# Shifting the split weights and the stationary operands by two unused buffers

### What is the reference?

```python
D_MODEL, SEQ, DEPTH = 1024, 256, 2
FFN_DENSE, N_EXPERTS, TOP_K, FFN_EXPERT = 2816, 8, 2, 3584

def _swiglu(x, wg, wu, wd):
    return (jax.nn.silu(x @ wg) * (x @ wu)) @ wd

def _moe(x, router, wg, wu, wd):
    logits = (x @ router).astype(jnp.float32)
    top_val, top_idx = lax.top_k(logits, TOP_K)
    top_w = jax.nn.softmax(top_val, axis=-1)
    gate = jnp.sum(jax.nn.one_hot(top_idx, N_EXPERTS, dtype=jnp.float32) * top_w[..., None], axis=-2)
    y = jnp.zeros_like(x)
    for e in range(N_EXPERTS):
        y = y + gate[..., e:e + 1].astype(x.dtype) * _swiglu(x, wg[e], wu[e], wd[e])
    return y

# per layer: h = h + mixer(rmsnorm(h)); h = h + ffn(rmsnorm(h)), ffn = _swiglu (even) or _moe (odd)
```

### What does the change do?

Two buffers that nothing reads or writes are allocated, of 48 and 144 floats in each partition (192 and 576 bytes). All buffers behind the first move by 192 bytes, those behind the second by 768. By the change's own words the split weight slots then lie at 320 and the stationary operands at 736 modulo 4096 bytes; so they lay at 128 and 4064. `ring_a` stays where it was; `ring_b`, allocated last, moves by 768 bytes. `y_hi`, `y_lo`, `pick` and `pickT` move by 768 bytes too.

```diff
@@ -172,6 +172,7 @@
 
         ring_a = sbuf("ring_a", [RING1, 4096])
+        sbuf("pad_weights", [48])
         w_hi = sbuf("w_hi", [NQ, 1024], F32R)
         w_lo = sbuf("w_lo", [NQ, 1024], F32R)
         h = sbuf("h", [T, D])
@@ -181,6 +182,7 @@
         gate_of = sbuf("gate_of", [T, ITEMS])
         active = ctx.enter_context(nc.sbuf_tensor("active", [1, ITEMS + 1], I32))
         expert = ctx.enter_context(nc.sbuf_tensor("expert", [1, ITEMS], I32))
+        sbuf("pad_acts", [144])
         xn = sbuf("xn", [T, D])
         xt_hi = sbuf("xt_hi", [KC, S], F32R)
         xt_lo = sbuf("xt_lo", [KC, S], F32R)
```

### What did one profiled run look like?

One profiled execution on the slowest core, in us unless ns is written; L12 is line 12 of the kernel. 1 busy time (PEld: TensorE's weight loads), 2 busy tenths in 40 slices (PEclk: granted clock), 3 DMA queues, 4 the chain that ended last, 5 costly groups with the idle time before them and its releaser, 6 DMA issues.

```text
span 1556.6 us, 20148 instructions
## 1 busy us (share of the span) xinstructions
PE 1450.9 (93%) x7038; PEld 1202.4 (77%) x7039; DVE 1172.0 (75%) x1203; ACT 1009.5 (65%) x1155; POOL 12.9 (1%) x25
## 2 busy tenths in 40 slices
PE   6967999997777999999999999999999999999995
PEld 5755999987566788788788878878878887887884
DVE  4645444454534899899899899989989989988994
ACT  5433444444533677777777777777778777777773
POOL 1000000000000000000000000000000000000000
PEclk9988999998967899999999999999999999999998
DMA  9513445354416699899899899989989989998940
GB/s 338 184 54 108 176 163 206 119 182 143 149 55 231 232 369 366 288 369 369 322 337 369 326 336 364 357 299 369 356 302 373 366 322 333 370 362 295 370 163 27
DMA packets 176932, 420.91 MB, mean 270 GB/s; under 512 B 3664, under 2 KB 7760, under 8 KB 176896
## 3 DMA queue, kind: packets, MB, share of 16 engines
q1 hardware_dynamic: 175344, 415.40, 73.0%
q0 software_dynamic: 1552, 5.02, 1.0%
HBM read 419.36 MB, written 1.05 MB: 270 GB/s over the span
## 4 chain that ended last, share of the span: by engine, by line
PE 90%; DVE 4%; ACT 3%; issue 1%; DMA 0%; DVEq 0%; ACTq 0%
PE ps L1209 24%; PE ps L1211 24%; PE ps L1210 24%; PE ps L1368 3%; PE ps L1370 3%; PE ps L1369 3%; PE ps L1460 2%; PE ps L1491 2%; PE ps L1278 1%; PE ps L1222 1%; ACT w_hi L661 1%; DVE w_lo L1112 1%; ACT xn L463 1%; PE ps L1529 0%; PE ps L1530 0%
## 5 line engine op out<-in xcount | busy, mean ns | idle before, releaser
L1112 DVE TENSOR_TENSOR w_lo<-ring_a,w_hi 128x1024 fp32r<-128x1024 f32 x384 | 458.6, 1222 | 41.7 <-ACT w_hi L661 39.6
L661 ACT ACTIVATE w_hi<-ring_a 128x1024 fp32r<-128x1024 f32 x384 | 399.2, 1057 | 79.1 <-PE ps L1211 78.2
L1112 DVE TENSOR_TENSOR w_lo<-ring_b,w_hi 128x1024 fp32r<-128x1024 f32 x288 | 347.3, 1223 | 36.5 <-ACT w_hi L661 35.4
L1209 PE MATMUL ps<-w_hi,xg_hi 128*128 128x512 f32 x896 | 361.0, 403 | 8.8 <-DVE w_lo L1112 7.9
L1211 PE MATMUL ps<-w_hi,xg_lo 128*128 128x512 f32 x896 | 356.2, 397 | 0.0
L1210 PE MATMUL ps<-w_lo,xg_hi 128*128 128x512 f32 x896 | 355.9, 397 | 0.0
L661 ACT ACTIVATE w_hi<-ring_b 128x1024 fp32r<-128x1024 f32 x288 | 301.6, 1059 | 61.7 <-PE ps L1211 61.7
L749 DVE TENSOR_TENSOR w_lo<-ring_a,w_hi 128x1024 fp32r<-128x1024 f32 (+2 forms) x119 | 140.4, 1192 | 135.8 <-ACT w_hi L453 135.7
L453 ACT ACTIVATE w_hi<-ring_a 128x1024 fp32r<-128x1024 f32 (+2 forms) x119 | 121.6, 1032 | 138.6 <-PE ps L1211 69.8
L1209 PEld LDWEIGHTS ps<-w_hi,xg_hi 128*128 128x128 f32 x896 | 169.2, 189 | 51.9 <-DVE w_lo L1112 11.7
L1211 PEld LDWEIGHTS ps<-w_hi,xg_lo 128*128 128x128 f32 x896 | 169.2, 189 | 41.3
(11 more groups left out here) (261 smaller groups left out, 1470.2 us busy)
## 6 DMA issues: line engine op xcount, KB each, us to landing
ring_a<-in_moe_wg SPq DMA_DIRECT2D x40, 2048.0 KB, 7.8
ring_a<-in_moe_wu SPq DMA_DIRECT2D x32, 2048.0 KB, 8.0
ring_b<-in_moe_wd SPq DMA_DIRECT2D x32, 2048.0 KB, 7.6
ring_b<-in_moe_wu SPq DMA_DIRECT2D x24, 2048.0 KB, 8.2
ring_a<-in_moe_wd SPq DMA_DIRECT2D x24, 2048.0 KB, 7.6
ring_b<-in_moe_wg SPq DMA_DIRECT2D x16, 2048.0 KB, 7.7
ring_a<-in_ffn_wg SPq DMA_DIRECT2D x5, 2048.0 KB, 8.8
ring_a<-in_ffn_wu SPq DMA_DIRECT2D x5, 2048.0 KB, 7.7
```

The costliest lines, as they stand in the source:

```text
L661: nc.scalar.activation(w_hi[:, (Q1 + q) % NQ, :], slot(j % RING2)[:, 1024 * k:1024 * k + 1024], ACT.Copy).then_inc(hi_done, 1)
L1112: v.tensor_tensor(w_lo[:, (Q1 + q) % NQ, :], slot(j % RING2)[:, 1024 * k:1024 * k + 1024], w_hi[:, (Q1 + q) % NQ, :].bitcast(F32), ALU.sub ...
L1209: pe.matmul(out_, a_hi, w_hi[:, q, c0:c1], start=first, stop=False)
```

### How long did it take before?

| What | Value |
|---|---|
| Time, median of 3 (lowest to highest) | 1557.86 us (1556.03 to 1558.9) |
| Profiled execution: its own time, its span | 1558.33 us, 1556.6 us |
| Mean granted TensorE clock | 0.963 |
| TensorE matmul (PE), weight load (PEld) busy | 1450.9 us (93%), 1202.4 us (77%) |
| VectorE (DVE), ScalarE (ACT) busy | 1172.0 us (75%), 1009.5 us (65%) |
| HBM read over the span | 419.36 MB, 270 GB/s |
| Chain that ended last | PE 90%, DVE 4%, ACT 3% |

### What did the forecast say?

The prediction took TensorE to bound the expert stage. About 13 us less there and a few more in the dense layers made 16 us less, from 1557.86 us to 1542 us, range 1522 to 1572.

### Faster or slower?

New time over old: 0.9961, so close to no change.

The changed kernel takes 1550.83 us (median; before 1557.86 us). The ratio is 0.9961, 95% interval 0.9951 to 0.9971: faster by 0.4%, or about 6 us, where 16 us (1.0%) were forecast. The direction was right and the time lies in the range, but the change is less than half of what was predicted.

What follows compares the result with a forecast made beforehand.

Steps and rivals of the forecast that it cites:

- TensorE sets the pace, and addresses set TensorE's: Expert stage: TensorE busy 198.98 of 200 us bounds it; time moves only if engine speed depends on addresses or transfers slow.
- three stretches of the trace before: Matmul starts before the change: 234 ns apart on split weights, 232 on c_hi, 227.5 with y moving and pickT stationary.
- the spacing would fall and not rise: Matmul starts move closer, faster 0.58; the other side, a rise of 6.5 ns, 26 us more, about 1584 us, slower 0.25.
- the term for the new distance: Expert stage split-weight matmuls: new addresses ease the clash of reads, gaining 13 us, about half of the possible 26 us.
- 6.5 ns as the most to be won per matmul: Expert stage: every split-weight matmul reaches the y spacing, 6.5 ns x 4032 = 26 us less.
- 3 us more for the dense layers: 512-column matmuls of the dense layers: a few us more gain on top of the experts' 13 us.
- The lower case of the prediction: Expert stage: split-weight matmuls reach only the c_hi spacing, 1.7 to 2 ns each, 7 to 8 us less.
- the transfers have room: Expert stage transfers, at 0.95 of their share and 352 GB/s, leave some five per cent and should not eat the gain.
- VectorE does not matter: Expert stage: VectorE and ScalarE wait on TensorE and are not expected to matter; no size given.
- a clash of the two reads: TensorE's reads of stationary and moving data clash slightly depending on address, which explains the differing spacings; up to 6.5 ns per matmul.

### Why the direction was right and the size wrong

**Main cause.** The time fell because the split-weight matmuls of 512 columns start closer together, and what moved their starts is the distance, modulo 512 bytes, between the address of the data that stream through TensorE (the split weights) and that of the stationary operand (128 columns of activations). The change took that distance from 160 to 96 and the mean spacing from 234.1 to 233.3 ns; the expert stage, with its 4032 such matmuls, went from 1027.4 to 1024.5 us. With the first unused buffer (192 bytes) alone, which moves both operands and keeps the distance at 160, the time stayed (ratio 1.0006, 0.9997 to 1.0015; spacing 234.1 ns). With the second (576 bytes) alone, distance 96, spacing and expert stage were those of the whole change (233.3 ns, 1024.4 us). At distance 0 modulo 512, in three layouts (the weights moved behind the small buffers, the second buffer made longer, or one buffer of 160 bytes alone), the spacing was 227.2 to 227.3 ns, the stage 1002 us, and the kernel took 1528 to 1529 us.

**Right: TensorE sets the pace, and addresses set TensorE's.** The prediction read from three stretches of the trace before (234, 232 and 227.5 ns for the same shape, type and engine) that the addresses of moving and stationary data relative to each other matter, and that the new ones would change the spacing. The runs bear out both. That the spacing would fall and not rise followed from nothing in its working; that part was luck.

**Wrong: the term for the new distance.** The prediction had 6.5 ns as the most to be won per matmul and booked half of it, about 13 us, and 3 us more for the dense layers. Half was a guess. Measured were 0.8 ns, 0.8 x 4032 = 3.2 us, of which the stage kept 2.9. The 3 us were too much as well: some 790 split-weight matmuls of 512 columns lie outside the expert stage, and at 0.8 ns they give 0.6 us. The lower case of the prediction, 1.7 to 2 ns as on `c_hi` (activations of the odd layer's mixer), was already too much. What the trace and the change had together was not put side by side: the eight fast matmuls, which scatter an expert's result y, had a distance of 4064 - 992 = 3072, six times 512 and six slices of the stationary operand, while 320 - 736 is no multiple of 512. That a multiple of 512 is what counts came out only with the runs; after them the fast case is seen to have been out of the change's reach. The gain is not even in step with the distance: 96 is nearer to 0 than 160 is, and got 0.8 ns of the 7.

**Right, but not by a wide margin: the transfers have room.** With one buffer of 160 bytes alone (distance 0, 227 ns) the transfers ran at 362 GB/s and 0.98 of their share in the window from 800 to 1000 us, against 352 and 0.95 before. They followed, with little left.

**Right for the change, not beyond it: VectorE does not matter.** Waits between 600 and 1500 us, first of the kernel before, then with the 160 bytes alone (who waited for whom: us in total, times, longest):

```profile
DVE w_lo L1112 <- ACT w_hi L661: 64.5, 276, 1.3
...
PEld ps L1209 <- DVE w_lo L1112: 10.2, 7, 1.5
```

```profile
DVE w_lo L1113 <- ACT w_hi L662: 25.0, 57, 1.3
...
PEld ps L1210 <- DVE w_lo L1113: 12.8, 14, 1.6
```

VectorE's waits for ScalarE's part of the split, its slack, fell from 64.5 to 25.0 us, and TensorE's weight loads waited for VectorE 14 times instead of 7. With the change alone both stayed (63.1 us; 7 times). At the short spacing 4032 x 6.85 ns = 27.6 us were to be won in the stage, and 25.4 us came; the added waits for VectorE are of the size of what is missing.

**The rest of the difference in the medians.** The profiled spans differ by 3.3 us, the medians by 7. Two profiled executions of the changed kernel with equal spacing and equal expert stages differed by 5.7 us, all of it before the experts, at a mean granted clock of 0.70 or 0.78 between 440 and 530 us. 14 of 28 executions of the changed kernel took under 1551 us, 4 of 52 of the kernel before under 1555 us; with the second buffer alone, at the same spacing, 3 of 12 took under 1551 us. Whether the change makes the short executions likelier, by bringing the mixer's work to other moments, stays open.

**Argued, not shown: a clash of the two reads.** In undisturbed stretches the spacing ran from 226.8 to 234.3 ns, with the instructions the same and only buffers moved. The Trainium skill, page "SBUF — State Buffer", section "Who interferes with whom", gives TensorE two independent read ports, one for the moving operand and one for weight loads, and says that "PE and ACT never wait on anyone". By that the two buffers would have changed nothing; this case's traces differ, and the measurement decides. That the two reads clash in some part of the memory is the likely reading; no run here shows the mechanism itself.

### What carries over to other kernels?

Where a stage is a chain of matmuls, read the distance between their starts, not their busy time, and compare stretches of the same shape with other operands: here that comparison pointed to 30 us that the page's 93% busy hid. Then work out, for each stretch, the addresses of the moving and the stationary operand and their distance modulo 512 bytes. That is here also the width of a stationary slice (128 float32 columns); whether another width or type would have another period was not tried. Putting the distance to 0 took one unused buffer of 160 bytes, and the ratio was 0.9802 (0.9786 to 0.9819).

### What did the runs show of the hardware?

- Spacing of 512-column fp32r matmuls at the full granted clock by the distance of the operands modulo 512 bytes: 226.8 ns at 0 (in stretches that wait for nothing), 233.3 at 96, 234.1 at 160, and, over 22 steps on the odd mixer's activations, 232.8 to 233.1 at 224, 229.2 to 229.7 at 320, 232.4 at 384. It is not monotone.
- The spacing is not one value but a repeating pattern. At distance 160 seven starts repeat (231, 234, 235, 233, 232, 237, 238 ns, give or take one), at 96 three (231, 232, 237, give or take one), at 0 every one is 226 or 227 once the stretch has settled. Seven starts are out of step with the three products that alternate, so that the same product is now 231 and now 238 ns ahead of the next: the pattern belongs to the sequence and not to one of its matmuls.
- The eight matmuls with y moving kept their own distance of 3072 in all these kernels, and still started 227 ns apart in the five layouts whose distance for the weights was 0 or 160, and 231 ns apart in the two where it was 96, so the distance of a matmul's own operands is not all. What ran just before counts too: at distance 0 the split-weight matmuls behind the four transposes of an expert's hidden units first start 224 to 236 ns apart, for five to nine steps, and only then settle at 226 or 227. The eight in the kernels at 96 show such values (224, 231, 236, 228, 233); whether theirs is the same settling was not tried.
